# The end of a head in an mLSTM layer: the output product's first waits, the samples' turn, and the next head's first numerator

**Profile.** One profiled execution on the slowest core, in us unless ns is written; L12 is line 12 of the kernel. 1 busy time (PEld: TensorE's weight loads), 2 busy tenths in 40 slices (PEclk: granted clock), 3 DMA queues, 4 the chain that ended last, 5 costly groups with the idle time before them and its releaser, 6 DMA issues. The chain is left out here.

```text
span 2261.0 us, 32879 instructions
## 1 busy us (share of the span) xinstructions
PE 2133.8 (94%) x13089; PEld 1872.3 (83%) x13089; DVE 1049.9 (46%) x1843; ACT 768.1 (34%) x1609; POOL 486.7 (22%) x479
## 2 busy tenths in 40 slices
PE   4999979998999999999999999985989989989998
PEld 4999977777999989998999899974668668668668
DVE  6222247845645305431543054315753753753762
ACT  3114658843333222332323232313422421421431
POOL 3000015632420001000100010001531531531540
PEclk8999989999999999999999999996999999999999
DMA  6631122013631332233223322228764764664772
GB/s 220 76 88 38 38 58 71 1 32 119 177 88 60 113 125 68 67 115 122 62 66 121 120 61 69 105 80 236 241 190 142 223 207 143 208 215 130 216 226 79
DMA packets 321886, 272.20 MB, mean 120 GB/s; under 512 B 57958, under 2 KB 268454, under 8 KB 321651
## 3 DMA queue, kind: packets, MB, share of 16 engines
q1 hardware_dynamic: 307854, 221.58, 33.2%
q10 hardware_dynamic: 13880, 48.52, 6.6%
HBM read 168.89 MB, written 102.11 MB: 120 GB/s over the span
## 5 line engine op out<-in xcount | busy, mean ns | idle before, releaser
L369 ACT ACTIVATE sb_whi<-sb_wraw 128x1024 fp32r<-128x1024 f32 x108 | 114.1, 1058 | 455.5 <-PE ps L390 379.8
L374 DVE TENSOR_TENSOR sb_wlo<-sb_wraw,sb_whi 128x1024 fp32r<-128x1024 f32 x108 | 140.0, 1297 | 270.1 <-ACT sb_whi L369 263.8
L390 PE MATMUL ps<-sb_h1h,sb_whi 128*128 128x358 f32 x1152 | 252.9, 327 | 0.0
L390 PE MATMUL ps<-sb_h1h,sb_wlo 128*128 128x358 f32 x1152 | 252.8, 327 | 0.0
L390 PE MATMUL ps<-sb_h1l,sb_whi 128*128 128x358 f32 x1152 | 251.4, 326 | 0.0
L390 PEld LDWEIGHTS ps<-sb_h1h,sb_whi 128*128 128x128 f32 x1152 | 199.0, 189 | 2.0 <-issue 1.8
L390 PEld LDWEIGHTS ps<-sb_h1l,sb_whi 128*128 128x128 f32 x1152 | 199.2, 189 | 0.0
L390 PEld LDWEIGHTS ps<-sb_h1h,sb_wlo 128*128 128x128 f32 x1152 | 199.1, 189 | 0.0
L1049 POOL COPY sb_ctail<-sb_xr 128x3 f32<-128x3 f32 x16 | 3.0, 186 | 698.2 <-DVE sb_xr L1182 698.2
L1770 PE MATMUL pm<-sb_cst,sb_qs 128*128 128x512 f32 x256 | 133.4, 603 | 0.1
L390 PE MATMUL ps<-sb_hh,sb_whi 128*128 128x358 f32 x480 | 116.7, 352 | 15.8 <-DVE sb_hl L412 12.6
(11 more groups left out here) (398 smaller groups left out, 4669.4 us busy)
## 6 DMA issues: line engine op xcount, KB each, us to landing
sb_scs<-state_mlstm_c SPq DMA_DIRECT2D x32, 1024.0 KB, 5.7
sample_mlstm_c<-sb_scs SPq DMA_DIRECT2D x32, 1024.0 KB, 4.9
sb_wraw<-mlstm_w_in SPq DMA_DIRECT2D x48, 512.0 KB, 3.9
sb_wraw<-swa_w_in SPq DMA_DIRECT2D x20, 512.0 KB, 3.8
scratch_ga<-sb_st ACTq DMA_DIRECT2D x16, 537.0 KB, 2.9
scratch_gb<-sb_st ACTq DMA_DIRECT2D x16, 537.0 KB, 4.3
scratch_v<-sb_st ACTq DMA_DIRECT2D x16, 537.0 KB, 2.9
scratch_q<-sb_st ACTq DMA_DIRECT2D x16, 537.0 KB, 2.8
```

What stands on the lines that cost most here:

```text
L369: act.activation(whi[q][:, :], wraw[q][:, :], ACT.Copy).then_inc(sem("w_hi"), 1)
L374: dve.tensor_tensor(wlo[q][:, :], wraw[q][:, :], whi[q][:, :].bitcast(F32), ALU.subtract)\
L390: last = pe.matmul(ps[s][:, g, 0:GRP], w[:, kk, c * P:(c + 1) * P], x[:, kk, g * GRP:(g + 1) * GRP], start=(kk == 0 and i == 0), stop=(kk ...
```

**Timings so far.**

- median of three runs: 2267.84 us
- profiled execution: 2262.78 us, span 2261.0 us
- TensorE matmul busy: 2133.8 us, 94% of the span
- VectorE busy: 1049.9 us, 46%
- ScalarE busy: 768.1 us, 34%
- GpSimd busy: 486.7 us, 22%
- mean granted TensorE clock: 0.971 of full speed
- chain that ended last, its largest line: L1813 (output product), 9%

**Reference program.**

```python
def step(carry, xs):                       # one chunk of a head; C is 512 x 512
    C, n, m = carry
    ...
    s = jnp.einsum('bthd,bjhd->btjh', qc, kc) * w_intra
    num = jnp.einsum('btjh,bjhd->bthd', s, vc) + w_inter[..., None] * jnp.einsum('bthd,bhde->bthe', qc, C)
    den = jnp.sum(s, axis=2) + w_inter * jnp.einsum('bthd,bhd->bth', qc, n)
    h = num / jnp.maximum(jnp.abs(den), jnp.exp(-m_t))[..., None]
    ...
    C_new = decay[..., None, None] * C + jnp.einsum('bjhd,bjhe->bhde', kc * wk[..., None], vc)
...
h_norm = ((h_cell - mu) * lax.rsqrt(var + EPS)).reshape(B, T, M_INNER) * head_norm
h_out = (jax.nn.sigmoid(o_pre) * h_norm).astype(h.dtype)
y = ((h_out + skip * xc) * jax.nn.silu(z)) @ w_out
```

**Change tried.** Three things move on TensorE's side. The output product's first tile no longer waits for nine chunks and for all state updates: it waits for the chunks that begin below column 716, which are seven. The samples' chunk is turned back between groups 0 and 1 of tile 0 and those of tile 1, and the wait for all state updates stands ahead of tile 1. At a head's start the wait for the last tile's eviction (`o_done`) goes behind the three numerator matmuls of chunk 0, and the row-sum matmul of chunk 0, which writes the bank that the eviction reads, follows it; the signal `small_ready` goes from the last numerator matmul to that one.

```diff
         if entry:
             return enter_samples, samples_taken, enter_first, first_taken, enter_sums
-        if not (isinstance(h, int) and h == 0):
-            pe.wait_ge(sem("o_done"), KT * h)
-        else:
+        if h == 0:
             pe.wait_ge(sem("col_done"), 1)
             enter_samples()
             enter_first()
@@
-            pe.matmul(SM[0:n, 0:1], swb[r][0:n, 0:n], ones[0:n, 0:1], start=(c == 0), stop=True)
+            if c > 0:
+                pe.matmul(SM[0:n, 0:1], swb[r][0:n, 0:n], ones[0:n, 0:1], start=False, stop=True)
             wait_apart(pe, sem("sw_hi"), NP * h + c + 1)
             wait_apart(pe, sem("sw_lo"), NP * h + c + 1)
             wait_apart(pe, sem("kv_lo"), 2 * NP * h + 2 * c + 1)
             for i, (w, v) in enumerate(((swh, vh), (swh, vl), (swl, vh))):
                 last = pe.matmul(pm[0][0:n, :], w[r][0:n, 0:n], v[r][0:n, :], start=(c == 0 and i == 0), stop=(i == 2))
+            if c == 0:
+                pe.wait_ge(sem("o_done"), KT * h)
+                last = pe.matmul(SM[0:n, 0:1], swb[r][0:n, 0:n], ones[0:n, 0:1], start=True, stop=True)
             last.then_inc(sem("small_ready"), 1)
@@
-        pe.wait_ge(sem("ul_done"), NCH * h + NP)
-        pe.wait_ge(sem("c_done"), NU * h + NU)
+        covered = sum(x < 2 * GRP for x in COL0[0:NP])
+        pe.wait_ge(sem("ul_done"), NCH * h + covered)
         pe.wait_ge(sem("o_lo"), 4 * h + 1)
         out_part(0, (0, 1))
+        back(NCH - 1)
+        pe.wait_ge(sem("c_done"), NU * h + NU)
         out_part(1, (0, 1))
-        back(NCH - 1)
         pe.wait_ge(sem("ul_done"), NCH * h + NCH)
         pe.wait_ge(sem("u_zero"), 2)
         for i in range(2):
```

**Forecast.** TensorE bounds the kernel in the recurrence's heads, so only its idle can be won: 18.2 us at the output product plus 2.1 us between heads, 20.3 us, gives 2247.5 us; 1 us of clock makes 2246.5 us, range 2241 to 2252.

**Outcome.** The kernel now needs 1.0% less time.

With the change the kernel takes 2245.53 us (median of five runs, 2241.63 to 2251.27) against 2267.84 us before (median of five, 2266.25 to 2276.93): 22.3 us less. The ratio is 0.9895 with a 95% interval of 0.9876 to 0.9914, which is 19.5 to 28.1 us. The profiled execution took 2245.53 us, with a span of 2243.7 us against 2261.0 us.

A forecast was written before the change was run, and what follows sets the result against it.

The forecast's parts named there:

- The prediction's own sum of waits: TensorE at head ends and starts: 18.2 us of output product waits plus 2.1 us of eviction waits, 20.3 us.
- The first wait was for columns that the first tiles don't read: Ahead of the output product: first two groups don't read chunk 8, so the wait goes, 2.60 us in the first head.
- The samples' turn between the tiles covers the second wait and stalls for nothing: In the output product: row is there by the turn, tile 1's 3.9 us cover 1.9 us; first head's wait 1.95 us.
- The numerator fits into the eviction wait: Between heads: three numerator matmuls, 0.7 us, fit within the 1.37 us wait; 2.1 us over three head starts.
- The granted clock: After the gap and behind a head's start: fewer gaps should mean fewer low-clock stretches; 1 us taken.
- The way to the other side: Moved work leaves TensorE at half clock some 50 us longer, costing 25 us, 2272 us; chance of slower 0.02.

**Why the prediction was right.**

It gave 2246.5 us (2241 to 2252); 2245.53 us was measured (median of five, 2241.63 to 2251.27), 22.3 us less than before, with an interval from 19.5 to 28.1. The main cause is idle time of TensorE at the end of each head that now holds work it had to do anyway: its waits for the low part of the gated output fell from 18.2 us to none and its wait for the last tile's eviction from 4.1 to 1.7 us. The three parts of the change were run one by one. In heads where the clock was full throughout, the stretch from the samples' numerator to the next head's first state update went from 61.43 us to

| part alone | that stretch | less per head |
|---|---|---|
| product's first wait for seven chunks instead of nine | 58.75 us | 2.68 us |
| samples' turn between tiles 0 and 1 | 59.43 us | 2.00 us |
| next head's first numerator ahead of the eviction wait | 60.72 us | 0.71 us |
| all three | 56.04 us | 5.39 us |

They add up to 5.39 us: none feeds on another, and since the clock was full on both sides, none of it is the clock's. Over four heads, the third part in three, that is 20.8 us, less 0.3 us that the third part costs in the first head: 20.5 of the 22.3 us measured. The prediction's own sum of waits was 20.3 us. (The gains of the whole kernel with one part each, 3.9, 9.8 and 12.7 us, add up to 26.4 us, but each has an interval of 3.5 us or more to both sides; the stretch is the sharper measure.)

- **The first wait was for columns that the first tiles don't read.** Predicted 2.60 us a head; 2.68 was measured, and with this wait alone changed the kernel went from 2272.07 to 2261.95 us (ratio 0.9957, 0.9936 to 0.9978). It was the wait for the chunks that held TensorE up, and not the one for the state updates, which stood beside it: in the first head the last update had ended at 1672.83 us, TensorE was free at 1674.31 us and went on at 1676.92 us, and in the other heads the last update was as early. The wait behind the tiles kept its 1.95 us, so the two had to be taken away separately.
- **The samples' turn between the tiles covers the second wait and stalls for nothing.** Predicted 1.95 us a head; 2.00 was measured, in the kernel with this alone. In the changed kernel the row was ready 0.7 us before its turn (1684.34 against 1685.08 us), and its low part 2.07 us before it was read.
- **The numerator fits into the eviction wait.** Predicted 0.70 us a head start, 0.71 measured with it alone (whole kernel: ratio 0.9983, 0.9965 to 1.0000, which by itself would not have shown it). VectorE now gets its signal behind the row sum; no cost of that shows, as TensorE's waits for the two states that VectorE updates in the chunk loops were 3.9 and 2.6 us before and 3.8 and 2.4 us after. What the prediction left out is the first head, where there is nothing to wait for and the new order costs 0.3 us (2.33 us before and 2.67 after, from the samples' last row sums to the first state update).
- **The granted clock.** I took 1 us for it, arguing that fewer gaps mean fewer half-clock stretches. This is the step that holds least. At the product's start the clock of 2.4 GHz fell to 1.2 GHz in three of four heads of the kernel before, which cost about 1.5 us each, 4.6 us in all, and in none of the kernel after. Behind a head's start, after a wait of 0.6 to 1.4 us, the two profiles lost 8.5 us to it before and some 10.3 us after: no gain there. The net is some 3 us in this pair of profiles. But with the samples' turn alone moved the same 4.6 us went although the first gap was still there, and behind the head starts the profiles of six kernels lost between 8.5 and 15.4 us. So neither the 3 us nor the 1 us can be put to the change, and that the total came within 1 us is partly luck: five runs of the same kernel span 2241.63 to 2251.27 us.
- **The way to the other side,** some 50 us more at half clock from the moved work, did not come; behind the head starts it was some 2 us more.

That the clock was not the main cause is shown by the clean stretch, 61.43 against 56.04 us at full clock on both sides. A kernel with ten matmuls of no use in the product's first gap (2.56 of 2.60 us, the waits met at the same moments) took 2269.25 against 2272.07 us, a ratio of 0.9992 (0.9973 to 1.0011), so at most 6 us of gain. It is weaker evidence, since two half-clock stretches came behind its second gap, where the kernel before had three behind the first. Busy time of no use gained nothing that can be measured; the gain came from putting work there that TensorE had to do anyway.

The two profiled spans differ by 17.3 us only, less than the 22.3 us of the medians. The profile after lost 5.07 us before the first head's chunk loop, all but the 0.3 us named above at places where nothing was changed: the granted clock between 200 and 400 us, for one, was 0.92, against 0.94 before, by an estimate from these two numbers up to 4 us. The gain is read from the stretch that was changed and from the timed runs, not from the difference of two spans.

**What to carry to other kernels.**

When the engine that bounds a kernel waits, ask of each wait whether the next instructions read what it waits for: a semaphore count for "all chunks" ahead of work that reads seven of nine cost 2.6 us a head. Put the start of a chain through other engines (here a turn and 2 us of gating and splitting) as early in that engine's order as its input allows, and independent work behind it. Such gains of 0.7 to 2.7 us each can be added up from the rows of waits before anything is run, each at the shorter of the two, the wait or the work that covers it: 1.37 us of wait with 0.70 us of work gave 0.71. Look also at the one place where there is nothing to wait for: there the new order cost 0.3 us.

**What the hardware showed that I had not expected.**

A half-clock stretch cost about 1.5 us where it fell in the product (62.94 against 61.43 us). Before the change one stood at the end of the 2.60 us gap, or up to 0.7 us behind it, in three heads of four, and with the numerator alone moved in two of four. With the samples' turn alone moved the same gap was there in full in three heads and none came. With the first gap filled or closed, in eight heads, none came at the product's start but three came behind the 1.95 us gap that was left. With both gaps closed, in four heads, there was none. In the last head of two kernels (the numerator alone, the turn alone) one came ahead of the gap, some 1.8 us behind a wait of 0.8 us. So in these profiles the gap neither decides such a stretch nor is always needed for it. Whether moving the turn makes them rarer by itself, as 12.7 us of gain for 8.0 us of waits suggests, stays open.

Behind a head's start the granted clock was at half in every one of the six profiles. In the kernel after it was 0.51 over the seven microseconds from 1737 to 1744 us, while TensorE was busy for 7.00 of them. What stood ahead of the fall was the wait of 0.58 us and then 2 us of matmuls on 16 rows; no run tells which of the two counts.

The Trainium skill, in "TensorE: Matmul & The Clock Gate", under "What's actually happening", says that the clock gate follows how busy the array has lately been. The stretches at the gaps of 2.60 and 1.95 us agree with that; the two ahead of a gap and those behind the head starts came with waits of 0.6 to 1.4 us only.
